# Convolution input projections: one 512-column matmul for two activation halves, in blocks of 256 channels

**Profile.** The page is one execution under the profiler, slowest core; times in us unless marked ns, Lnnn a source line. Parts: engine busy times, 40 slices in busy tenths (PEclk is TensorE's granted clock), DMA queues, the critical chain, the costliest instruction groups (busy, mean ns, idle before and its releaser), DMA issues.

```text
span 3380.1 us, 43397 instructions
## 1 busy us (share of the span) xinstructions
PE 3279.9 (97%) x17994; PEld 2845.1 (84%) x17994; DVE 2253.8 (67%) x2699; ACT 1690.3 (50%) x2090; POOL 46.8 (1%) x90
## 2 busy tenths in 40 slices
PE   4899999999999999999999999999999999999998
PEld 3789889888888878898898888888798899988887
DVE  7878878866676556786666676655577776544454
ACT  4455764643433445556646544334447865434343
POOL 0000000000000000000000000000000000000000
PEclk8999999999999999999999999999999999999999
DMA  9854566567777654444544577765545443455554
GB/s 403 325 187 174 200 252 252 197 232 273 270 278 277 227 206 175 175 152 175 185 175 164 185 264 268 277 220 190 196 183 191 181 165 131 174 213 198 188 188 147
DMA packets 102916, 719.29 MB, mean 213 GB/s; under 512 B 12176, under 2 KB 12256, under 8 KB 18752
## 3 DMA queue, kind: packets, MB, share of 16 engines
q1 hardware_dynamic: 93888, 675.38, 54.0%
q0 software_dynamic: 8256, 37.64, 3.1%
q10 hardware_dynamic: 576, 3.50, 0.3%
HBM read 710.08 MB, written 6.40 MB: 212 GB/s over the span
## 4 chain that ended last, share of the span: by engine, by line
PE 88%; DVE 7%; DMA 2%; ACT 2%; issue 1%; DVEq 0%; ACTq 0%
PE G L1277 81%; DVE LL L1875 2%; DMA RAW<-w_ada_turned_packed_dram 2%; PE BD L1389 1%; DVE S L2079 1%; PE BA L1416 1%; DVE RAW L1868 1%; PE BD L1451 1%; DMA KV<-in_x_dram 1%; PE BC L1402 0%; PE BE L1332 0%; DVE RAW L1886 0%; PE BA L1470 0%; PE BC L1470 0%; PE BC L1434 0%
## 5 line engine op out<-in xcount | busy, mean ns | idle before, releaser
L1511 ACT ACTIVATE HH<-RAW 128x2048 fp32r<-128x2048 f32 x546 | 1044.8, 1914 | 1096.7 <-PE G L1277 1019.1
L1875 DVE TENSOR_TENSOR LL<-RAW,HH 128x2048 fp32r<-128x2048 f32 x546 | 1248.0, 2287 | 370.5 <-ACT HH L1511 370.0
L1277 PE MATMUL G<-HH,UH 128*128 128x512 f32 x2496 | 994.2, 398 | 35.1 <-DVE LL L1875 23.4
L1277 PE MATMUL G<-LL,UH 128*128 128x512 f32 x2496 | 977.0, 391 | 0.0
L1277 PE MATMUL G<-HH,UL 128*128 128x512 f32 x2496 | 976.7, 391 | 0.0
L1277 PE MATMUL G<-UH,HH 128*128 128x256 f32 x2080 | 602.0, 289 | 5.7 <-DVE LL L1875 5.6
L1277 PE MATMUL G<-UH,LL 128*128 128x256 f32 x2080 | 588.8, 283 | 0.0
L1277 PE MATMUL G<-UL,HH 128*128 128x256 f32 x2080 | 588.7, 283 | 0.0
L1277 PEld LDWEIGHTS G<-HH,UH 128*128 128x128 f32 x2496 | 471.7, 189 | 137.4 <-DVE LL L1875 26.1
L1277 PEld LDWEIGHTS G<-LL,UH 128*128 128x128 f32 x2496 | 471.4, 189 | 100.4
L1277 PEld LDWEIGHTS G<-HH,UL 128*128 128x128 f32 x2496 | 471.7, 189 | 97.9 <-issue 2.9
(11 more groups left out here) (387 smaller groups left out, 2329.0 us busy)
## 6 DMA issues: line engine op xcount, KB each, us to landing
RAW<-in_w_in_packed_dram SPq DMA_DIRECT2D x402, 1024.0 KB, 4.8
RAW<-w_ada_turned_packed_dram SPq DMA_DIRECT2D x96, 1024.0 KB, 5.0
RAW<-in_w_out_packed_dram SPq DMA_DIRECT2D x48, 1024.0 KB, 4.8
RAW<-in_w_o_ssd_packed_dram SPq DMA_DIRECT2D x32, 1024.0 KB, 4.9
RAW<-in_w_o_fox_packed_dram SPq DMA_DIRECT2D x16, 1024.0 KB, 5.2
RAW<-in_w_o_dsa_packed_dram SPq DMA_DIRECT2D x16, 1024.0 KB, 4.8
RAW<-in_w_proj_a_packed_dram SPq DMA_DIRECT2D x16, 1024.0 KB, 4.8
RAW<-in_w_proj_b_packed_dram SPq DMA_DIRECT2D x16, 1024.0 KB, 4.8
```

Of the source, the lines that this page charges most:

```text
L1277: mm = pe.matmul(to, lt, rh, start=first, stop=end, skip_group_check=True)
L1511: a.activation(HH[g % NH][:, :n], RAW[buf(ch["f"])][:, :n], ACT.Copy).then_inc(*hi_done.up(g))
L1875: v.tensor_tensor(LL[buf(f)][:, :n], RAW[buf(f)][:, :n], HH[g % NH][:, :n].bitcast(F32), ALU.subtract).then_inc(*lo_done.up(g))
```

**Old kernel.**

| what | value |
|---|---|
| median of three runs | 3382.77 us (3380.96 to 3383.23) |
| profiled execution, span | 3380.1 us |
| mean granted TensorE clock | 0.992 |
| PE (matmuls) busy | 3279.9 us, 97% |
| DVE (VectorE) busy | 2253.8 us, 67% |
| ACT (ScalarE) busy | 1690.3 us, 50% |
| chain that ended last | PE 88%, DVE 7%, DMA 2%, ACT 2%, issue 1% |
| line 1511, ACT, HH from RAW, 546 times | 1914 ns each |
| line 1875, DVE, LL from RAW and HH, 546 times | 2287 ns each |
| line 2079, DVE, a tap, 144 times in the largest group | 481 ns each |

**Computes.**

```python
SEQ = 256; D_MODEL = 2048; CONV_WIDTH = 4
CONV_CH = SSD_WIDTH + 2 * SSD_GROUPS * SSD_STATE      # 3072 channels
...
def causal_depthwise_conv(x, w, b):
    K, C = w.shape
    out = lax.conv_general_dilated(
        x, w[:, None, :].astype(x.dtype), window_strides=(1,), padding=((K - 1, 0),),
        dimension_numbers=("NWC", "WIO", "NWC"), feature_group_count=C)
    return out + b.astype(x.dtype)
...
def hybrid_layer(...):                                # layers 0 and 1
    u = rms_norm(x, norm_w) * (1.0 + scale[:, None, :]) + shift[:, None, :]
    proj = jnp.dot(u, w_in)
    (fq, fk, fv, ff, fg, dq, dk, dv, iq, ik, iw, dg,
     sz, sxbc, sdt, mg) = jnp.split(proj, split_points, axis=-1)
    ...
    y_dsa = dsa_attention(dq, dk, dv, iq, ik, iw)     # index scores, top 64 keys of each query
    xbc = jax.nn.silu(causal_depthwise_conv(sxbc, conv_w, conv_b))
    xs, bs, cs = jnp.split(xbc, [SSD_WIDTH, SSD_WIDTH + SSD_GROUPS * SSD_STATE], axis=-1)
    ...
def centred_depthwise_conv(u, w, b):                  # third layer, 2048 channels
    s = u.shape[1]
    up = jnp.pad(u, ((0, 0), (CONV_LEFT, CONV_WIDTH - 1 - CONV_LEFT), (0, 0)))
    y = b
    for tap in range(CONV_WIDTH):
        y = y + up[:, tap:tap + s] * w[tap]
    return y
...
def second_block(...):
    z = rms_norm_2(x, norm_pre_w[l]) @ w_in[l]
    u_lru, g_lru, q, k, v, g_attn, m_lru, m_attn = jnp.split(z, split_at, axis=-1)
    u = centred_depthwise_conv(u_lru, conv_w[l], conv_b[l])
    ...
```

**Change tried.** The convolution blocks take 256 channels instead of 512, and their chunks 1024 rows by 256 columns instead of 512 by 512; the number of chunks stays the same. The first four tiles of the third layer stay as they were. UH and UL become the two halves of one buffer, UU, so that for one chunk row the high and low activations lie next to one another. Instead of three matmuls of 256 columns for each weight tile there are one of 512 (high weights by both activation halves) and one of 256 (low weights by the high half). The two halves land in two halves of one PSUM bank: ScalarE copies the first to SBUF, VectorE adds the second, and the taps, and the Identity, then read this sum from SBUF.

```diff
@@ -246,6 +246,17 @@
             if i == 1 and b["soon"]:
                 self.until(b["soon"]()[0])
         return b
+
+    def wide(self, w, c0, evac, ready, **kw):
+        chunks = []
+        for kc in range(KT // 8):
+            src = (*w, kc * 1024, 1024, [(c0, 256)])
+            parts = [("ab", j, 0, j * P, P, 0) for j in range(2)]
+            chunks.append({"src": src, "w": 256, "nk": 8, "k0": kc * 8, "parts": parts})
+        return self.block(chunks, evac, ("U", 0), ready, KT, **kw)
 
     def wblock(self, w, c0, evac, ready, kind="cm", x=("U", 0), kts=KT, begun=False, **kw):
         chunks = []
@@ -439,14 +450,18 @@
 
     def conv(l, jb):
         def steps(b):
-            for ct in range(jb * 4, jb * 4 + 4):
+            for ct in range(jb * 2, jb * 2 + 2):
                 o.tok_block["conv", l, ct] = b
+                if ct % 2 == 0:
+                    put("conv_in", l, ct)
                 put("conv", l, ct)
                 if 0 < ct <= 20:
                     put("conv_turn", l, ct - 1)
                     ended("conv_putd", l, ct - 1)
-                if ct % 4 == 3:
-                    o.blocks[b]["free_by"] = ("conv_silu", l, ct)
+                if ct % 2 == 0:
+                    o.tok_block["conv", l, ct + 1] = b
+                    put("conv_in", l, ct + 1)
+                    o.blocks[b]["free_by"] = ("conv_sum", l, ct + 1)
                 if ct == 23:
                     ended("conv_bc", l, ct)
                 yield
@@ -672,9 +687,9 @@
         side_ended("misc_done", l)
         yield
 
-    def conv2(jb):
+    def conv2(c0, n):
         def steps(b):
-            for ct in range(jb * 4, jb * 4 + 4):
+            for ct in range(c0, c0 + n):
                 o.tok_block["conv2", ct] = b
                 put("conv2", ct)
                 ended("conv2_tap", ct, 2)
@@ -742,7 +757,7 @@
         o.att_prog["dsa", l] = [{"done": False} for _ in range(2)]
         o.side.add(o.when([dkv_b] + dq_b, attention("dsa", l)))
         o.ada["every"] = 0
-        conv_b = [o.wblock(w, SX + j * 512, conv(l, j), u_ready) for j in range(6)]
+        conv_b = [o.wide(w, SX + j * 256, conv(l, j), u_ready) for j in range(12)]
         o.ssd_prog[l] = [{"done": False} for _ in range(4)]
         o.side.add(o.when(conv_b, ssd(l)))
         o.ada["every"] = (2, 5) if l == 0 else 0
@@ -784,8 +799,10 @@
     def u_ready2(kk):
         return "u_lo", 2, kk // 2
 
-    u_b = [o.wblock(w, j * 512, conv2(j), u_ready2, needs=None if j else (lambda k0, e=entered: e[:k0 // 4 + 1]),
-                    soon=None if j else (lambda e=entered: e)) for j in range(4)]
+    u_b = [o.wblock(w, 0, conv2(0, 4), u_ready2, needs=lambda k0, e=entered: e[:k0 // 4 + 1],
+                    soon=lambda e=entered: e)] * 4
+    for j in range(2, 8):
+        u_b += [o.wide(w, j * 256, conv2(2 * j, 2), u_ready2)] * 2
     lru_prog = [{"done": False} for _ in range(4)]
     o.side.add(lru(u_b, lru_prog))
     qkv_b = [o.wblock(w, 4096 + j * 512, heads(("q2", 2, j)), u_ready2, kind="tm") for j in range(4)]
@@ -846,8 +863,8 @@
         c.__exit__(None, None, None)
         LL.append(sb(f"LL{i}", [P, 2048], F32R))
     HH = [sb(f"HH{i}", [P, 2048], F32R) for i in range(NH)]
-    UH = sb("UH", [P, KT, S], F32R)
-    UL = sb("UL", [P, KT, S], F32R)
+    UU = sb("UU", [P, KT, 2, S], F32R)
+    UH, UL = UU[:, :, 0, :], UU[:, :, 1, :]
     QQ = sb("QQ", [P, 16, S])
     KV = sb("KV", [P, 16, S])
     XS = sb("XS", [P, 4096])
@@ -1109,6 +1128,11 @@
     def freed(key):
 
         return gemm_done.at(o.freed[key])
+
+    def conv2_in(ct):
+        if ct < 4:
+            return GB[o.blocks[o.tok_block["conv2", ct]]["set"]][ct // 2][:, (ct % 2) * S:(ct % 2 + 1) * S]
+        return CV[ct % 2][:, 0:S]
 
     def reader(f):
         name, *event = o.fetches[f]["reader"]
@@ -1263,12 +1287,17 @@
                     name, *event = b["ready"](kk)
                     pe.wait_ge(*C[name].at(*event))
                 x0 = b["x"][1]
-                for j in range(3):
+                for j in range(2 if kind == "ab" else 3):
                     w_, x_ = (hv, hv, lv)[j], (xh, xl, xh)[j]
                     first = (b["n"], bi) not in started
                     started.add((b["n"], bi))
                     end = kk == b["kts"] - 1 and j == 2
-                    if kind == "cm":
+                    if kind == "ab":
+                        w_ = (hv, lv)[j]
+                        end = kk == b["kts"] - 1 and j == 1
+                        to = GB[b["set"]][bi][:, 0:(512, S)[j]]
+                        lt, rh = w_[:, k, c0:c0 + P], (UU[:, kk, :, :].rearrange("p a b -> p (a b)"), UH[:, kk, :])[j]
+                    elif kind == "cm":
                         to = GB[b["set"]][bi][:, off:off + S]
                         lt, rh = w_[:, k, c0:c0 + P], x_[:, x0 + kk, :]
                     else:
@@ -1616,19 +1646,22 @@
                 a.wait_ge(*evac_before("silu", key, j))
             a.activation(S1[:, :], GB[o.blocks[b]["set"]][j][:, :], ACT.Tanh, scale=0.5).then_inc(*silu_tanh.up(key, j))
 
-        def conv_psum(l, ct):
-            return GB[o.blocks[o.tok_block["conv", l, ct]]["set"]][(ct % 4) // 2][:, (ct % 2) * S:(ct % 2 + 1) * S]
-
-        def conv(l, ct):
-            y, th = CV[ct % 2][:, 0:S], CV[ct % 2][:, S:2 * S]
-            a.wait_ge(*multiplied(o.tok_block["conv", l, ct]))
+        def conv_in(l, ct):
+            b = o.tok_block["conv", l, ct]
+            a.wait_ge(*multiplied(b))
             if ct < 2:
-                a.wait_ge(*evac_before("conv", l, 0))
+                a.wait_ge(*evac_before("conv_in", l, 0))
             elif ct < 18:
                 a.wait_ge(*conv_turned.at(l, ct - 2))
             else:
                 a.wait_ge(*conv_bc.at(l, ct - 2))
-            a.activation(y, conv_psum(l, ct), ACT.Identity, bias=PB[:, 96 + ct:97 + ct],
+            a.activation(CV[ct % 2][:, S:2 * S], GB[o.blocks[b]["set"]][ct % 2][:, 0:S],
+                         ACT.Copy).then_inc(*conv_copied.up(l, ct))
+
+        def conv(l, ct):
+            y, th = CV[ct % 2][:, 0:S], CV[ct % 2][:, S:2 * S]
+            a.wait_ge(*conv_sum.at(l, ct))
+            a.activation(y, th, ACT.Identity, bias=PB[:, 96 + ct:97 + ct],
                          scale=PB[:, 72 + ct:73 + ct]).then_inc(*conv_main.up(l, ct))
             a.wait_ge(*conv_tap.at(l, ct, 2))
             a.activation(th, y, ACT.Tanh, scale=0.5).then_inc(*conv_tanh.up(l, ct))
@@ -1807,8 +1841,11 @@
             a.wait_ge(*multiplied(b))
             a.wait_ge(*evac_before("conv2", ct))
             a.wait_ge(*x_kept.at(2))
-            a.activation(xsT[:, ct, :], GB[o.blocks[b]["set"]][(ct % 4) // 2][:, (ct % 2) * S:(ct % 2 + 1) * S],
-                         ACT.Identity, bias=PA[:, 16 + ct:17 + ct],
+            src = conv2_in(ct)
+            if ct >= 4:
+                a.activation(src, GB[o.blocks[b]["set"]][ct % 2][:, 0:S], ACT.Copy).then_inc(*conv2_copied.up(ct))
+                a.wait_ge(*conv2_sum.at(ct))
+            a.activation(xsT[:, ct, :], src, ACT.Identity, bias=PA[:, 16 + ct:17 + ct],
                          scale=PA[:, 64 + ct:65 + ct]).then_inc(*conv2_main.up(ct))
 
         def lru_gates(ct):
@@ -2079,18 +2116,27 @@
                     v.scalar_tensor_tensor(to, of, weight(j), to, ALU.mult, ALU.add).then_inc(*done.up(*key, n))
                     n += 1
 
+        def conv_in(l, ct):
+            b = o.tok_block["conv", l, ct]
+            s = CV[ct % 2][:, S:2 * S]
+            v.wait_ge(*conv_copied.at(l, ct))
+            v.tensor_tensor(s, s, GB[o.blocks[b]["set"]][ct % 2][:, S:2 * S], ALU.add).then_inc(*conv_sum.up(l, ct))
+
         def conv(l, ct):
-            b = o.tok_block["conv", l, ct]
             y, th = CV[ct % 2][:, 0:S], CV[ct % 2][:, S:2 * S]
-            ps = GB[o.blocks[b]["set"]][(ct % 4) // 2][:, (ct % 2) * S:(ct % 2 + 1) * S]
-            taps(conv_tap, conv_main, (l, ct), ps, y, lambda j: PB[:, j * 24 + ct:j * 24 + ct + 1], [3, 2, 1, 0])
+            v.wait_ge(*conv_sum.at(l, ct))
+            taps(conv_tap, conv_main, (l, ct), th, y, lambda j: PB[:, j * 24 + ct:j * 24 + ct + 1], [3, 2, 1, 0])
             v.wait_ge(*conv_tanh.at(l, ct))
             v.scalar_tensor_tensor(y, th, 1.0, y, ALU.add, ALU.mult).then_inc(*conv_silu.up(l, ct))
 
         def conv2(ct):
             b = o.tok_block["conv2", ct]
-            ps = GB[o.blocks[b]["set"]][(ct % 4) // 2][:, (ct % 2) * S:(ct % 2 + 1) * S]
-            taps(conv2_tap, conv2_main, (ct,), ps, xsT[:, ct, :], lambda j: PA[:, 32 + j * 16 + ct:33 + j * 16 + ct],
+            s = conv2_in(ct)
+            if ct >= 4:
+                v.wait_ge(*conv2_copied.at(ct))
+                v.tensor_tensor(s, s, GB[o.blocks[b]["set"]][ct % 2][:, S:2 * S], ALU.add).then_inc(*conv2_sum.up(ct))
+                v.wait_ge(*conv2_sum.at(ct))
+            taps(conv2_tap, conv2_main, (ct,), s, xsT[:, ct, :], lambda j: PA[:, 32 + j * 16 + ct:33 + j * 16 + ct],
```

(22 more changed lines are left out.)

**Outcome.** The kernel now needs 0.78% more time.

The changed kernel took 3408.39 us (median of four runs, 3406.59 to 3411.51) against 3382.77 us: the ratio is 1.0078, 95% interval 1.0064 to 1.0092. The forecast was 3385 us in a range of 3370 to 3397 us. The kernel became slower by 25.6 us.

A forecast was written before the change was run, and what follows sets the result against it. TensorE was taken to set the time nearly everywhere, with VectorE full in layer 0's convolution. Terms +8 - 1 + 0 - 2.4 gave about +4 us, shrunk a little for waits falling into idle time: 3385 us, range 3370 to 3397.

The forecast's parts named there:

- TensorE saves about 12 us in matmuls: All three convolutions: 960 weight-tile passes save about 12.5 ns each, 12 us in all.
- The rates behind the forecast: TensorE matmul times from the profile: 119 ns for 256 columns, 225 ns for 512.
- VectorE is full in layer 0's convolution: Layer 0's convolution: VectorE busy 50.7 of 60 us, 6.97 us between low splits without another gap, so no slack.
- the price of the summing: VectorE per chunk: 0.45 us addition, less 0.15 us, plus 0.4 us waiting; 0.7 us, about 8 us in layer 0.
- a dozen chunks: Layer 0: the dozen or so chunks in which VectorE is full and the summing costs time.
- a gain of 1 us: Layer 0's first chunks: a little of TensorE's matmul gain stays, 1 us.
- The idle time of VectorE: Strongest opposing case: added work fits VectorE's 9 idle us per 60, kernel near 3371 us; faster by over 0.2%: 0.30.
- the 0.15 us that the taps were to save: VectorE: three taps no longer reading PSUM save some 0.15 us per tile.
- The new waiting: VectorE: addition waits for ScalarE's copy, taps for the later Identity; on average perhaps 0.4 us per tile.
- Layer 1 ended near zero as forecast: Layer 1: with less VectorE load, cost and gain about cancel, entered as 0.
- the 4.8 us of matmul time forecast: TensorE's matmul saving in each hybrid layer, layers 0 and 1: 4.8 us.
- The third layer was forecast to gain 2.4 us: Third layer: 12 by 16 weight-tile passes save TensorE 2.4 us, and that gain stays.

**Why the prediction was wrong.**

The forecast was 3385 us: its terms added up to about 4 us of loss, shrunk to 2. Measured were 25.6 us, 3408.4 us. **The main cause is the addition that VectorE makes for each tile of 128 channels, with the waits before and behind it, in stages where VectorE had no slack.** With that addition alone taken out (same blocks, same matmuls, same ScalarE copies, banks freed at the copy, no later than at the sum) the kernel took 3379.3 us, ratio 0.9990 to the kernel before: 29 us less than the changed one. With the summing path alone (ScalarE's copy and VectorE's addition) put into the kernel before, it took 3418.8 us.

- **That TensorE saves about 12 us in matmuls was roughly right, perhaps too high in size.** Three matmuls of 256 columns took 357 to 360 ns, one of 512 with one of 256 took 347 to 353 ns: 4 to 13 ns per weight tile instead of 12.5, 4 to 12 us in all. (The rates behind the forecast, 119 and 225 ns, give 13.4 rather than 12.5.) The columns streamed did stay as many; the weight loads did not, there are 960 fewer, as of the matmuls. The Trainium skill, page "TensorE: Matmul & The Clock Gate", section "Back-to-back issue gap", gives columns / 2.4 + 2.5 ns as the spacing of an isolated matmul at the full clock; worked out from that page, an estimate, this is 109 ns for 256 columns and 216 ns for 512. This case's float32 stream with a weight load each time measured 119 to 120 ns and 225 ns, and the measurement decides.
- **That VectorE is full in layer 0's convolution was right.** TensorE's waits for the low split (the low part of a weight chunk, which VectorE writes) went from 4.9 to 16.2 us between 205 and 385 us.
- **The step that failed is the price of the summing.** It was put at 0.7 us a chunk over a dozen chunks, about 8 us, less a gain of 1 us, for a net of 7 us in layer 0. The net loss there was 17.2 us, by the start times of VectorE's same low splits in the two traces. Eleven intervals between low splits, every second one of the stage, grew by 1.7 to 2.6 us, 22.0 us together, and 4.8 us came back in the others. Both factors were too small: the price was 1.0 us a tile on average (0.86 at first, up to 1.3 in the last eight tiles), and it was paid for 22 tiles, not for a dozen. The idle time of VectorE ahead of that dozen, about 9 us in 60, did not absorb it. Of the terms of the price, the 0.15 us that the taps were to save by not reading PSUM is shown by no run: they took 483 ns from SBUF against 481 from PSUM. The new waiting, put at 0.4 us, was 0.74 us for the Identity in every second chunk, and in the last eight tiles also 0.75 to 1.03 us for ScalarE's copy. Over the whole stage, though, VectorE's waits for the Identity came to 12.0 us against 13.5 before; what grew was its busy time, by 12.1 us, and the waits for the copy, 6.1 us that were not there before.
- **Layer 1 ended near zero as forecast, but by luck.** Cost and gain did not cancel in its convolution: that stage lost 5.2 us (the lag went from 17.4 to 22.6 us). Ten chunks later the lag was 16.5 us. The kernel before has a wait of 1.9 us there and a stretch at the lower clock (mean 0.97 from 1535 to 1602 us, which I estimate at 2 us), and the changed one has neither; the rest of the 6.1 us is not explained. All kernels with blocks of 256 channels in that layer gained at this place, 2.6 to 6.1 us, and the one with blocks of 512 and the summing did not; why the smaller blocks avoid that wait stays open. With the addition taken out the convolution stage gained 5.2 us, close to the 4.8 us of matmul time forecast.
- **The third layer was forecast to gain 2.4 us and lost 7.3 us; this step missed a mechanism.** Its first block still has 512 channels and four tiles to evacuate, and the plan starts the third block only when all four are done, now after a second block of two chunks instead of four. TensorE stood still for 4.16 us and then ran at 1.2 GHz for about 5 us (640 ns a pair instead of 347, granted clock 0.66 from 2510 to 2520 us). By the same page of the Trainium skill, section "What's actually happening", the full clock is a state that the array's activity brings about and idleness takes away; the trace agrees, with the wait of 4.16 us ahead of the slow pairs. The addition is not behind this wait: it was 4.2 us in each of the three kernels without the addition that kept the two block sizes. With 256 channels in the first block too, the wait was gone and the layer, counted from ahead of its first block, lost 3.3 us instead of 7.2, 2.9 of them by low split 396, at its first block; with the whole layer as before it lost nothing, and the kernel took 3402.8 us.
- **Smaller blocks as such are not the cause,** though they can be. With blocks of 256 channels and three matmuls, but banks freed by the last operation of a tile, the kernel took 3406.9 us and TensorE waited 17.6 us for banks in layer 0. The changed kernel frees them at the sum and has no such wait there.

Summed from those start times: 0.4 at the start, 17.2 in layer 0, nothing from there to the third layer, 7.3 in the third layer, 24.9 us.

**What to carry to other kernels.**

Where an engine's interval from one piece of work to the next is filled by its own operations and the waits between them, price a new operation there by its duration plus each hand-over to the other engine, before and behind it, and count it for every chunk of the stage in which the low split sets the pace: here an addition of 0.42 us cost 0.9 to 1.3 us a tile of 128 channels, against the 0.06 to 0.2 us of matmul time that it bought (16 weight tiles at 4 to 13 ns). When blocks get smaller, compare what the old, larger block still has to evacuate with the time of the new block beside it. And when an experiment takes an operation out, keep what else hangs on it, such as the release of a buffer: two of the kernels here, which had neither the addition nor the early release of the banks, pointed to the block size for that reason.

**What the runs showed that was not expected.**

A tap of three-operand form on VectorE took 481 ns with one operand in PSUM and 483 ns with both in SBUF, while ScalarE's Identity of 256 columns took 557 ns out of PSUM and 601 ns out of SBUF (median of 48 each): moving the source to SBUF made ScalarE slower.
